# Products of constants in TensorE's waits, in a two-block transformer kernel

### What is the reference?

```python
def rmsnorm(x, g):
    xf = x.astype(jnp.float32)
    y = xf * lax.rsqrt(jnp.mean(xf * xf, axis=-1, keepdims=True) + EPS)
    return (y * g.astype(jnp.float32)).astype(x.dtype)

# first block, 2 layers
    xn = rmsnorm(h, norm_mix[layer])
    ...
    h = h + mix
    h = h + memory_cross_attention(rmsnorm(h, norm_xattn[layer]), mem_n, ...)
    h = h + conv_ffn(rmsnorm(h, norm_ffn[layer]), ...)

# second block, 4 layers
    h_l = rms_norm(x_lat, g_norm_mix[i]) * (1.0 + sc1_l) + sh1_l
    ...
    x_lat = x_lat + gt1_l * y_l
    h_l = rms_norm(x_lat, g_norm_mlp[i]) * (1.0 + sc2_l) + sh2_l
    x_lat = x_lat + gt2_l * sq_relu_mlp(h_l, w_mlp_in[i], w_mlp_out[i])
```

### Which lines change?

A new function `warm(n)` takes a bank, makes n matmuls of 256 float32 columns of the constants with the matrix of ones, and gives the bank back; nothing reads it. Calls with fixed counts are put before waits of TensorE's program: before the sum of a norm (`ahead`), after it (`behind`), and at the ends of stages. Over the whole program these are 743 matmuls. The other engines' programs are untouched.

```diff
+WARM = 256
...
+    def warm(n, among=None):
+
+        key = ("warm", warmed[0])
+        warmed[0] += 1
+        bank = take(key, among)
+        for _ in range(n):
+            nc.tensor.matmul(bank[:, 0:WARM], k.ones, k.con_t[:, 0:WARM])
+        k.banks.give(key)
...
-    def norm(tag, T):
+    def norm(tag, T, ahead=0, behind=0):
+        if ahead:
+            warm(ahead)
         ones_sum(tag, k.scr[2], T, k.norm_dve.at(("acc", tag, KD - 1)))
+        if behind:
+            warm(behind)
...
+                if j == 0 and ahead:          # attention: once, before the first transposes
+                    warm(ahead)
...
         fill(2, "sgu")
+        warm(32)
...
         product("od_w_in", "gate", k.xn, ready, S)
+        warm(35)
...
+        warm(7)
         head_norm(2)
...
         fill(1, ("x", layer))
+        warm(10)
...
-        norm(("f", layer), S)
+        norm(("f", layer), S, 8, 10)
...
         product("gla_w_g1", ("low", g), k.xn, ready, T2, among=FIVE_BANKS)
+        warm(19, FIVE_BANKS)
         logits(0)
...
         fill(2, ("gla", layer, "end"))
+        warm(28 if last else 34, FIVE_BANKS)
...
+        warm(66)                              # conv layer, before the depthwise products
...
-        norm("ln", T2)
+        norm("ln", T2, 42, 40)
...
-            norm("mix1", S)
+            norm("mix1", S, 5, 10)
     norm("final", S)
+    warm(36)
...
-        norm(("m", layer), T2)
+        norm(("m", layer), T2, 14 if layer else 0, 18 if layer else 0)
...
-        norm(("f2", layer), TO)
+        norm(("f2", layer), TO, 13 if layer else 6, 10 if last else 18)
```

More of the change, by code:

```diff
@@ L603, in tensor_program @@
     mod = dict(step=0, done=[], turned=0)
+    warmed = [0]
     def take(key, among=None):
@@ L733, in ones_sum, with attention @@
             *k.ones_sum.up(tag))
-    def norm(tag, T):
+    def norm(tag, T, ahead=0, behind=0):
+        if ahead:
+            warm(ahead)
         ones_sum(tag, k.scr[2], T, k.norm_dve.at(("acc", tag, KD - 1)))
-    def attention(a, marks):
+        if behind:
+            warm(behind)
+    def attention(a, marks, ahead=0):
         tag, units = a.tag, a.units
@@ L782, in moba_layer @@
         product("ev_w_in", "p", k.xn, xn_of("mix0"), S)
-        attention(k.moba_attention(), [k.evac_act.at(("v", 0, 1))])
+        attention(k.moba_attention(), [k.evac_act.at(("v", 0, 1))], 12)
         fill(3, "pool")
         for g in range(4):
+            if g:
+                warm(6)
             bank = take(("pool", g))
@@ L920, in conv_ffn @@
         fill(2, ("ffn", layer))
-        norm(("f", layer), S)
+        norm(("f", layer), S, 8, 10)
         for c in range(0, FC, 4):
+            if c + 4 > FC:
+                warm(7)
             product("ffn_w_up", ("gate", layer, c), k.xn, xn_of(("f", layer)), S)
@@ L1006, in gla_layer @@
         product("gla_w_g1", ("low", g), k.xn, ready, T2, among=FIVE_BANKS)
+        warm(19, FIVE_BANKS)
         logits(0)
         product("gla_w_in", ("gq", g), k.xn, ready, TO, among=FIVE_BANKS, mid={0: lambda: logits(1)})
+        if last:
+            warm(33, FIVE_BANKS)
         product("gla_w_in", ("gk", g), k.xn, ready, T2, among=FIVE_BANKS)
@@ L1080, in grouped_layer @@
                 among=FIVE_BANKS)
-        attention(k.grouped_attention(), [k.mix_dve.at(("rotated", 9)), k.evac_act.at(("av", 0, 3))])
+        attention(k.grouped_attention(), [k.mix_dve.at(("rotated", 9)), k.evac_act.at(("av", 0, 3))], 12)
         product("attn_w_out", "ao", a["oT"], attended("g", 32), T2)
@@ L1092, in tensor_program @@
     pe.wait_ge(*k.vec_in.at("vec"))
-    norm("mix0", S)
+    norm("mix0", S, 0, 12)
     for layer in range(2):
@@ L1108, in tensor_program @@
         finish_modulation(layer, 3)
-        norm(("m", layer), T2)
+        norm(("m", layer), T2, 14 if layer else 0, 18 if layer else 0)
         fill(2, ("m", layer))
+        if not layer:
+            warm(8)
         if layer % 3 == 0:
```

### Where does the old version spend its time?

The page is one execution under the profiler, slowest core; times in us unless marked ns, Lnnn a source line. Parts: engine busy times, 40 slices in busy tenths (PEclk is TensorE's granted clock), DMA queues, the critical chain, the costliest instruction groups (busy, mean ns, idle before and its releaser), DMA issues. The chain is left out here.

```text
span 3397.6 us, 43817 instructions
## 1 busy us (share of the span) xinstructions
PE 3084.1 (91%) x17956; PEld 2549.2 (75%) x17956; DVE 2154.3 (63%) x3267; ACT 1463.0 (43%) x2337; POOL 0.2 (0%) x4
## 2 busy tenths in 40 slices
PE   6899987999988989999898699998978999988899
PEld 5789976789986567888773478887647887765799
DVE  5658767456855656666659476665555767556655
ACT  5446555355645343323333542223563313253544
POOL 0000000000000000000000000000000000000000
PEclk9899989999999999999998799999999999989899
DMA  6455554554553123555330035553103555331455
GB/s 200 131 154 161 176 160 137 169 177 137 165 158 111 44 69 125 165 168 173 118 99 0 26 123 169 179 167 103 56 1 93 176 163 164 110 98 33 130 186 155
DMA packets 226425, 436.09 MB, mean 128 GB/s; under 512 B 14673, under 2 KB 51793, under 8 KB 226225
## 3 DMA queue, kind: packets, MB, share of 16 engines
q1 hardware_dynamic: 223616, 428.83, 40.3%
q10 hardware_dynamic: 2608, 4.46, 0.4%
HBM read 432.19 MB, written 1.05 MB: 128 GB/s over the span
## 5 line engine op out<-in xcount | busy, mean ns | idle before, releaser
L1806 DVE TENSOR_TENSOR wlo_t<-raw_t,whi_t 128x1024 fp32r<-128x1024 f32 (+2 forms) x640 | 753.2, 1186 | 877.9 <-ACT whi_t L1146 876.6
L1146 ACT ACTIVATE whi_t<-raw_t 128x1024 fp32r<-128x1024 f32 (+2 forms) x640 | 652.4, 1027 | 1175.6 <-PE bank L707 1110.6
L705 PE MATMUL bank<-xn_hi,whi_t 128*128 128x256 f32 (+1 forms) x2720 | 919.1, 338 | 90.3 <-DVE xn_lo L2373 34.7
L707 PE MATMUL bank<-xn_hi,wlo_t 128*128 128x256 f32 (+1 forms) x2720 | 902.1, 332 | 0.0
L706 PE MATMUL bank<-xn_lo,whi_t 128*128 128x256 f32 (+1 forms) x2720 | 902.0, 332 | 0.0
L705 PEld LDWEIGHTS bank<-xn_hi,whi_t 128*128 128x128 f32 x2720 | 522.9, 192 | 173.1 <-issue 68.0
L706 PEld LDWEIGHTS bank<-xn_lo,whi_t 128*128 128x128 f32 x2720 | 523.3, 192 | 49.3 <-issue 2.2
L707 PEld LDWEIGHTS bank<-xn_hi,wlo_t 128*128 128x128 f32 x2720 | 522.6, 192 | 49.5
L705 PE MATMUL bank<-mlp_hi,whi_t 128*128 128x512 f32 (+1 forms) x1024 | 373.3, 365 | 0.0
L707 PE MATMUL bank<-mlp_hi,wlo_t 128*128 128x512 f32 (+1 forms) x1024 | 371.4, 363 | 0.0
L706 PE MATMUL bank<-mlp_lo,whi_t 128*128 128x512 f32 (+1 forms) x1024 | 371.3, 363 | 0.0
(11 more groups left out here) (415 smaller groups left out, 4155.1 us busy)
## 6 DMA issues: line engine op xcount, KB each, us to landing
bg_t<-in_w_mod SPq DMA_DIRECT2D x192, 512.0 KB, 4.0
raw_t<-in_w_mlp_in SPq DMA_DIRECT2D x128, 512.0 KB, 4.7
raw_t<-in_w_mlp_out SPq DMA_DIRECT2D x128, 512.0 KB, 4.8
raw_t<-in_ffn_w_up SPq DMA_DIRECT2D x80, 512.0 KB, 4.5
raw_t<-in_gla_w_in SPq DMA_DIRECT2D x48, 512.0 KB, 3.7
raw_t<-in_ffn_w_down SPq DMA_DIRECT2D x44, 512.0 KB, 4.5
raw_t<-in_xattn_wkv SPq DMA_DIRECT2D x32, 512.0 KB, 4.8
raw_t<-in_od_w_in SPq DMA_DIRECT2D x24, 512.0 KB, 4.3
```

Of the source, the lines that this page charges most:

```text
L705: nc.tensor.matmul(out, hi[:, kk - k0, col], x_hi, start=start, stop=False)
L707: ins = nc.tensor.matmul(out, lo[:, kk - k0, col], x_hi, start=False, stop=stop)
L1146: nc.scalar.activation(k.pair[s % NPAIR][0][:, 0:size], k.raw[s % NRAW][:, 0:size], ACT.Copy).then_inc(*k.w_hi.up(s))
L1806: nc.vector.tensor_tensor(lo, k.raw[s % NRAW][:, 0:size], hi.bitcast(F32), ALU.subtract).then_inc(*k.w_lo.up(s))
```

### What were the times without the change?

| | |
|---|---|
| median of 3 runs | 3408.33 us (3405.77 to 3415.62) |
| profiled execution | 3399.31 us, span 3397.6 us |
| mean granted TensorE clock in it | 0.955 |
| TensorE busy | 3084.1 us (91%), 17956 matmuls |
| VectorE busy | 2154.3 us (63%) |
| ScalarE busy | 1463.0 us (43%) |
| DMA | 128 GB/s mean over the span |

### What did the forecast say?

TensorE, busy 91% of the span, was taken to bound the kernel. Of 84 us to get back, 15, 10 and 10 us came off, leaving about 49 us saved: 3360 us, range 3325 to 3390.

### Faster or slower?

New time over old: 1.0216, so slower.

The kernel became slower: 3483.53 us median (3481.26 to 3484.18) against 3408.3 us, a ratio of 1.0216 with a 95% interval of 1.0198 to 1.0234, so by 2%. The profiled execution spans 3481.4 us, 83.8 us more than before, although its mean granted clock rose from 0.955 to 0.987. VectorE's and ScalarE's busy times are unchanged.

What follows compares the result with a forecast made beforehand.

Steps and rivals of the forecast that it cites:

- the price of one filler: A float32 product of 256 columns was put at about 0.21 us at full clock, 743 of them at about 158 us.
- 313 us of idle time: TensorE's whole idle time in the profile before; the products were said to take half of it, standing at the long waits.
- 10 us were allowed for overruns: Where a filler starts at half clock, it lasts double and overruns its wait; 10 us taken off the gain.
- 33.7 us of waits for the squares: One of two sums of long TensorE waits, 33.7 and 29.3 us, at which the fillers were said to stand.
- 84 us to get back: Most the clock could return: about 30 episodes of some 10 us at half clock, 2.8 us of lost work each.
- 15 us for the places with few fillers: Attention and the delta levels stop often and briefly and get few or no fillers; about 15 us left out.
- 10 us for VectorE's pace: After a norm, full-clock TensorE waits for VectorE's xn_lo or the weight cut in the 256-token stages; about 10 us off.
- The path to a slower kernel: Fillers fail to hold the clock, cost 317 us against 313 us idle, delay norms' sums; near 3450 us, slower chance 0.04.

### Why was the prediction wrong?

**Main cause.** The filler products, 321 us in all, last nearly twice as long as the 43 stops of TensorE in which they stand, 181.5 us in all. With them these stops (from the last real matmul before the fillers to the first one behind) grew by 151.9 us, while the work between the stops shrank by 68.2 us, which makes the 83.8 us by which the profiled span grew. With half as many products at the same places the kernel was faster than before, 3383.5 us (ratio 0.9933), the stops were only 26.3 us longer, and the work between them shrank by 40.4 us.

**What failed: the price of one filler.** The prediction took 48 records in 20 us of the depthwise stage as 48 float32 products of 512 columns, and so 0.21 us for one of 256 columns and 158 us for 743. Those were 24 products, since the trace writes a float32 product as two records: the 743 fillers have 1486. Measured, a filler takes 0.43 us: doubling their number lengthened the stops by 320.9 us and the span by 313.7 us. The profile of before already told this: the depthwise convolution makes 3 x 31 = 93 products and its row counted x186. The Trainium skill, FP8 and Floating Point Precision, TensorE Precision Notes, gives four passes through the array for true FP32; by that, as an estimate, 4 x 256 columns at 2.4 GHz are 0.427 us. The trace agrees within about 1%, with two records of 0.216 us.

**What followed from it.** At 158 us the fillers seemed to fit in 313 us of idle time, and 10 us were allowed for overruns. At 321 us they do not fit: the stops in which they stand had 181 us in all, the rest of the idle time being elsewhere. Of the 33.7 us of waits for the squares that the prediction counted among those to be filled, 16.7 us was one wait at the start of the program, where no filler stands. Before the depthwise products the wait was 16 us and the 66 fillers took 28 us, and TensorE took up its input 12.9 us after it was ready. Five calls stand where TensorE had hardly waited at all (0.1 to 0.4 us between two matmuls); those five stops grew by 16.4 us. A sixth, in the last gated linear attention, looks the same but is not: TensorE waited 8.2 us for ScalarE (`gla_q`) six matmuls later. Taking a bank there without any product already makes the stop 9.95 us, so of its 14.17 us with the fillers only 4.2 us are overrun.

**What was right: the clock.** The forecast took 84 us to get back, less 15 us for the places with few fillers and 10 us for VectorE's pace, so 59 us net of the clock. Within the span half clock fell from 305 us to 90 us, and after the last norm the products ran 19 in 2 us at once instead of 11. Between the stops TensorE's busy time fell by 51.7 us, near the 59 us. The clock gave back far less than the 215 us by which half clock shrank: 99 us of these lay inside the stops, where there was no work to speed up, and work that does get the full clock gets back half its time.

**What is not clock.** The work between the stops shrank by 68.2 us, 16.5 us more than the busy time in it. About 8 us of that is the moved wait for `gla_q`; the rest goes with longer stops, which let VectorE and ScalarE run ahead. With half the fillers this gain is gone: the work between shrank by 40.4 us, 38.6 us of it busy time, and 5.1 us of short waits for VectorE's `xn_lo` came up behind the stops against 0.4 us before. Of the 10 us that the forecast took off for VectorE's pace, only 1.8 us showed in waits for `xn_lo` with all the fillers.

**The path to a slower kernel** named in the prediction priced the fillers at 743 x 0.42, which is 312 us and not the 317 us written there, and near what they cost; but for the wrong reason: it wanted the fillers to run at half clock. They ran at full clock and cost that anyway. That its 3450 us came nearer to the measured time than the forecast is luck.

**Ruled out.** Taking and giving the PSUM banks at the same places without any product left the time as before (ratio 1.0009, 1.0000 to 1.0019), so the disturbed rotation of banks explains next to none of the loss, though it moves one wait.

**Open.** The split of the 68.2 us rests on busy times of the profile, in which the ends of matmuls are modelled, and on the time that TensorE was busy at half clock between the stops (181 us before, 74 us after, which makes about 53 us by estimate). The two agree, but a run with equal stops and a low clock was not made.

### What carries over to other kernels?

Before filling a wait with useless work, measure one piece of it by start to start in the same trace, and check the number of records against the number of instructions in the program: a record need not be one instruction. Put fillers only where the engine really waits, and keep their sum shorter than the shortest form of that wait, since in this kernel the overrun came back only where the longer stop hid a later wait, while the clock gives back at most half of the low stretch behind it. Ask also how much of the half clock lies inside the waits themselves: that part gives back nothing. What the clock gives is then capped by the engine that feeds the next stage, so look at that engine's busy share in the first microseconds after the wait.

### What did the runs show of the hardware?

The clock did not need the waits to be filled to the brim. Before the change 102 us of the 181.5 us in the 43 stops passed at half clock. With half the fillers TensorE was still idle for 24.7 us inside the stops, in pieces of at most 2.4 us, and only 3.9 us there passed at half clock; with all the fillers it was 2.8 us. Over the whole span half clock lasted 106 us with half the fillers and 90 us with all of them, nearly all of it between the stops, where no fillers stand. The Trainium skill, TensorE: Matmul & The Clock Gate, Why this matters for your kernels, advises against long idle gaps between bursts of matmuls; the trace agrees, with the clock down in more than half of the stops' time before and up in nearly all of it once the gaps were short.

A float32 matmul of 256 columns stands in the trace as two MATMUL records of 0.216 us each (1486 records for 743 products), so time divided by records gives half its price.
